# A decoder layer streamed from HBM: the second MLP matrix in 1 MB halves of 8 KB pieces instead of 2 MB units of 16 KB pieces

## The chip, the cores and the metric

The kernel runs on the 8 cores of one Trainium2 chip. Each core computes 64 of the 512 tokens and needs every weight, so each core reads the whole weight stream from HBM by itself; the cores exchange nothing. The metric is device time in microseconds of the slowest core.

## What is computed

One decoder layer in float32: a Conformer convolution mixer, then a squared-ReLU MLP, both RMSNormed and modulated by shift, scale and gate vectors that come from a conditioning vector `c` through a large matrix `ada_w`. The change is in the MLP alone.

```
mod = silu(c) @ ada_w + ada_b              # sh1, sc1, g1, sh2, sc2, g2, 2048 each
h = rms_norm(x, norm1_g) * (1 + sc1) + sh1
y = conformer_conv(h, ...)                 # 2048 -> 4096, GLU, causal depthwise conv 31, LayerNorm, swish, 2048 -> 2048
x = x + g1 * y
h = rms_norm(x, norm2_g) * (1 + sc2) + sh2
x = x + g2 * (square(relu(h @ w1)) @ w2)   # w1: 2048 x 8192, w2: 8192 x 2048
out = rms_norm(x, final_g)
```

## The kernel before, in words

**The stream.** The host lays all matrices out as `stream`, 136 units of 128 rows x 4096 float32 (2 MB, a row is 16 KB), in the order in which the kernel uses them (`stream_order`, L68): "ada" units (two vectors' rows of the transposed `ada_w`), "in" and "out" units (the convolution's matrices), then the MLP: 16 hidden blocks of 512 channels, each with two "up" units (L78, w1) and two "down" units (L80, L82, w2). Down units follow their block by one; the last six down units stand in a row. Eight "ada" units with the last gate come at the very end. There are 32 up and 32 down units. A down unit holds two chunks of 128 rows of w2: its row r is row r of the first chunk (8 KB), then row r of the second (8 KB).

**The slots.** SyncE (SP) alone issues the stream (L239 to L248), unit by unit, into `raw`, 7 slots of 2 MB. Ahead of unit n it waits until unit n - 7 is used up (`wait_used`, L221): for MLP units that is when DVE has made the low part of the unit's last piece (`wlo_done`). Each slot has a semaphore `raw_in`; `wait_unit` (L215) waits for 16 per unit that has come into the slot. The last eight units come in column parts of their own (L245 to L248): twelve DMAs of 1 MB, then smaller ones.

**Dealt rows.** `dealt` (L53) makes one DMA whose destination partition 4c + d reads source row 32d + c, so that rows next to each other in HBM go to partitions four apart. What comes out of a product with such a unit is unaffected where rows are the contraction; but then the other operand must be in the same order. For the down units that operand is the hidden layer.

**The MLP.** A unit is two pieces of 2048 columns (`PIECES`, L107). For each piece ACT writes the high part `whi` (`split_hi`, L426 to L431), DVE the rest `wlo` (`split_lo`, L729 to L733), both in a ring of 3, and PE multiplies each with the stationary operand: four 512-column matmuls per part (`products`, L358; `high`, L383; `low`, L397). The high and low parts of the activations stand side by side in the 128 columns of the stationary operand. Up pieces add up in a PSUM bank [tokens, 512 channels]. After the last up piece of a block ACT copies the bank to `hid_rows` (`copy_hidden`, L532 to L536, issued ahead of `split_hi` of the third piece after it); the copy reads the channels in dealt order and writes them one behind the other. PE turns the four groups of 128 channels with four matmuls (`turn_hidden`, L371), ACT and DVE make relu, square and the high and low parts (L538, L750, L755), and the result multiplies the down pieces, chunk k of a block with group k.

Of the kernel before, what the change touches and what calls it, by code (L numbers as in the profile page):

```python
# [23 lines left out]
ACT = mybir.ActivationFunctionType  # L24

P = 128
# [14 lines left out]
SLOTS = 7  # L41
PIECE = UNIT // 2
# [10 lines left out]
def dealt(rows):  # L53

    return rows.rearrange("(d c) n -> c d n", c=GROUPS)


def dealt_columns(row):

    return row.rearrange("t (i d c) -> t i c d", i=HC, c=GROUPS)  # L60


def in_order(row):

    return row.rearrange("t (i c d) -> t i c d", i=HC, c=GROUPS)


def stream_order():  # L68

    units = [("ada", (SC1 + k, SH1 + k)) for k in range(KC)]  # L70
    for b in range(IN_BLOCKS):
        units += [("in", b, 0), ("in", b, 1), ("ada", (G1 + 2 * b, G1 + 2 * b + 1))]
    k = 0
    for u, n in enumerate(ADA_BEFORE_OUT):
        units += [("ada", (SC2 + k + i, SH2 + k + i)) for i in range(n)] + [("out", u)]
        k += n
    for j in range(HB):
        units += [("up", j, 0), ("up", j, 1)]  # L78
        if 0 < j < HB - 2:
            units += [("down", j - 1, 0), ("down", j - 1, 1)]  # L80

    units += [("down", j, half) for j in range(HB - 3, HB) for half in range(2)]  # L82

    return units + [("ada", (G2 + k, G2 + k + 1)) for k in range(0, KC, ADA_PER_UNIT)]


UNITS = stream_order()
NU = len(UNITS)


TAIL_UNITS = KC // ADA_PER_UNIT
# [16 lines left out]
UP_LAST = {UNITS[u][1]: p for p, (u, _) in enumerate(PIECES) if UNITS[u][0] == "up"}  # L108

HID_AFTER = [4] * (HB - 1) + [7]  # L110

PARAMS = [("ada_b", 6 * KC), ("norm1_g", KC), ("norm2_g", KC), ("final_g", KC), ("b_in", 2 * KC), ("b_dw", KC),
          ("ln_g", KC), ("ln_b", KC), ("b_out", KC), ("w_dw", KC * TAPS), ("mask", HALO)]
# [6 lines left out]
def trunk_kernel(nc, x, c, par, stream, out):  # L120
    with ExitStack() as ctx:
        def sb(name, shape, dt=F32, scope=ctx):
            return scope.enter_context(nc.sbuf_tensor(name, shape, dt, align_bytes=64))

        def sem(name):
            return ctx.enter_context(nc.semaphore(name))
# [3 lines left out]
        with ExitStack() as early:  # L130
            xh = sb("xh", [P, KC, TH], scope=early)
            h = sb("h", [P, KC, TH], scope=early)
            u = sb("u", [P, KC, TH], scope=early)
# [17 lines left out]
        hid_rows = sb("hid_rows", [P, 2, N])  # L151
# [12 lines left out]
        ps = ctx.enter_context(nc.psum_tensor("ps", [P, 8, N], F32))  # L164
# [4 lines left out]
        UP_BANK, HID_TURN, FIN_TURN, FIN_BANK = (4, 5), (6, 7), (6, 7, 4, 5), 0  # L169
# [16 lines left out]
        raw_in = [sem(f"raw_in{i}") for i in range(SLOTS)]  # L186
# [16 lines left out]
        hid_copied, hid_turned, relu_done = sem("hid_copied"), sem("hid_turned"), sem("relu_done")  # L203
# [8 lines left out]
        def slot(unit):  # L212
            return raw[:, unit % SLOTS, :]

        def wait_unit(eng, unit):  # L215
            eng.wait_ge(raw_in[unit % SLOTS], 16 * (unit // SLOTS + 1))

        def index_of(kind, unit):
            return sum(UNITS[i][0] in kind for i in range(unit))
# [1 line left out]
        def wait_used(eng, unit):  # L221

            kind = UNITS[unit][0]
            if kind == "ada":
                eng.wait_ge(ada_used, ADA_PER_UNIT * (index_of(("ada",), unit) + 1))
            elif kind in ("in", "out"):
                eng.wait_ge(f32_used, index_of(("in", "out"), unit) + 1)
            else:
                eng.wait_ge(wlo_done, max(p for p, q in enumerate(PIECES) if q[0] == unit) + 1)
# [6 lines left out]
        block = ctx.enter_context(nc.Block())  # L236

        @block.sync
        def _(sp):  # L239
            for unit in range(NU):  # L240
                if unit >= SLOTS:
                    wait_used(sp, unit - SLOTS)
                if unit < NU - TAIL_UNITS:
                    sp.dma_start(slot(unit), dealt(stream[unit])).then_inc(raw_in[unit % SLOTS], 16)
                for i, (_, _, of, at, _, n) in enumerate(TAIL):  # L245
                    if of == unit:
                        sp.dma_start(slot(unit)[:, at:at + n], dealt(stream[unit][:, at:at + n])  # L247
                                     ).then_inc(tail_in[i], 16)  # L248
            for i, (a, b) in enumerate(STORES):
                sp.wait_ge(out_ready, i + 1)  # L250
                sp.dma_start(dealt(out[:, a * T:b * T]), normed[:, a:b, :].rearrange("p k t -> p (k t)")
                             ).then_inc(out_done, 16)
            sp.wait_ge(out_done, 16 * len(STORES))
# [162 lines left out]
        def _(act):  # L416
# [20 lines left out]
            for n in range(NB):  # L437
                ins = act.activation(cs[:, n * N:(n + 1) * N], ps[:, n, :], ACT.Silu)
# [25 lines left out]
            def copy_rows(b):  # L464
                act.wait_ge(f32_used, 2 * b + 2)
                if b >= 2:
                    act.wait_ge(in_turned, b - 1)
                act.activation(in_order(rows[0:TH, b % 2, :]), dealt_columns(ps[0:TH, IN_BANK[b % 2], :]), ACT.Copy).then_inc(rows_ready, 1)  # L468
# [35 lines left out]
            for n in range(NB):  # L504
                act.wait_ge(f32_used, 2 * IN_BLOCKS + ROW_UNITS + n + 1)
                if n >= 2:
                    act.wait_ge(y_turned, n - 1)
                act.activation(in_order(rows[0:T, n % 2, :]), dealt_columns(ps[0:T, n, :]), ACT.Copy).then_inc(y_rows, 1)  # L508
                if n >= 1:
                    act.wait_ge(x1_done, HC * n)  # L510
                    if n >= 3:
                        act.wait_ge(x1_summed, n - 2)
                    act.activation(square[:, (n - 1) % 2, :], x1[:, HC * (n - 1):HC * n, :].rearrange("p k t -> p (k t)"),
                                   ACT.Square).then_inc(x1_sq, 1)
# [17 lines left out]
            def copy_hidden(j):  # L532
                act.wait_ge(piece_used, UP_LAST[j] + 1)
                if j >= 2:
                    act.wait_ge(hid_turned, j - 1)
                act.activation(in_order(hid_rows[:, j % 2, :]), dealt_columns(ps[:, UP_BANK[j % 2], :]), ACT.Copy).then_inc(hid_copied, 1)  # L536

            def hidden_hi(j):  # L538
                act.wait_ge(hid_turned, j + 1)
# [10 lines left out]
            copy_before = {q + 3: j for j, q in UP_LAST.items()}  # L550
            high_before = {q + HID_AFTER[j]: j for j, q in UP_LAST.items()}
            for p in range(WS, len(PIECES)):
# [54 lines left out]
        def _(dve):  # L607
# [152 lines left out]

            square_before = {q + HID_AFTER[j]: j for j, q in UP_LAST.items()}
            low_before = {q + HID_AFTER[j] + 1: j for j, q in UP_LAST.items()}
            for p in range(WS, len(PIECES)):
# [17 lines left out]
            def tail_product(t, column):  # L781
                _, _, unit, at, lo, n = TAIL[t]
                dve.wait_ge(tail_in[t], 16)
                product(column, slot(unit)[:, at:at + n], n, lo)
# [92 lines left out]
```

## Time and profile before

| | us |
|---|---|
| median of 3 runs | 855.4 (854.52 to 856.4) |
| the profiled execution | 855.22 |
| its span, slowest core (4) | 853.4 |
| spans of the eight cores | 848.5 to 853.4 |
| busy: PE, DVE, ACT | 541.7, 642.5, 327.2 |

The span is the time from the first to the last instruction of the slowest core; 1.8 us of the execution's time lie outside it. The profile cuts the span in 40 slices; a digit is the busy share in tenths, 9 being 90% or more. DMA there is the mean busy share of the core's 16 DMA engines.

### The profile page before, as it was taken

The page shows a single profiled execution, that of the slowest core. Times are in us where ns is not written, and L with a number is a line of the kernel's source. Part 1 is how long each engine was busy: PE and PEld are TensorE (multiplying, and loading weights), DVE is VectorE, ACT ScalarE, POOL GpSimd, SP SyncE. Part 2 cuts the span into 40 slices and gives each one's busy share as a digit, 9 for nine tenths or more (in the row PEclk, how much of TensorE's full clock was granted, in tenths as well). Part 3 has the DMA queues.
Part 4 walks back from the last instruction along what each step waited for, and adds up shares of the span by engine and source line. Part 5 has one row for each costly group of instructions (what it writes and reads, how often), then busy time and mean ns, then how long its engine had stood idle before and what let it go on. Part 6 is the DMA issues. An engine that isn't in the chain of part 4 may idle for free.

```text
span 853.4 us, 5450 instructions; the slowest of 8 cores (848.5 to 853.4 us)
## 1 busy us (share of the span) xinstructions
PE 541.7 (63%) x1800; PEld 306.7 (36%) x1800; DVE 642.5 (75%) x980; ACT 327.2 (38%) x373; POOL 0.7 (0%) x6
## 2 busy tenths in 40 slices
PE   4200068798983544467778888787777778777722
PEld 2100023333431111113456665554454455555511
DVE  0796725989999995445388888777777777877797
ACT  2221100000001400000367877667666666676422
POOL 0000000000000000000000000000000000000000
PEclk9999999999996577769789999999999998999955
DMA  8999999999999999999999999999999999999994
GB/s 269 342 343 349 341 345 337 341 348 339 346 340 338 343 349 345 347 342 343 347 339 347 347 337 346 335 348 344 347 343 347 345 342 342 349 344 342 343 327 158
DMA packets 22350, 287.26 MB, mean 337 GB/s; under 512 B 2481, under 2 KB 3121, under 8 KB 4401
## 3 DMA queue, kind: packets, MB, share of 16 engines
q1 hardware_dynamic: 22032, 285.75, 97.3%
q10 hardware_dynamic: 290, 1.17, 0.5%
q8 instruction: 14, 0.23, 0.1%
q14 instruction: 14, 0.11, 0.0%
HBM read 286.38 MB, written 0.52 MB: 336 GB/s over the span
## 4 chain that ended last, share of the span: by engine, by line
DMA 57%; DVE 26%; PE 7%; ACT 4%; SPq 3%; issue 2%; ACTq 0%; DVEq 0%
DMA raw<-stream 55%; DVE wlo L732 10%; DVE raw L623 8%; PE ps L258 7%; DVE conv L670 6%; ACT whi L431 3%; SPq L247 3%; DMA xh<-x 2%; ACT relu L543 0%; DVE h L746 0%; DVE conv L667 0%; DVE hid L758 0%; DVE u L654 0%; DVE normed L740 0%; DVE h L643 0%
## 5 line engine op out<-in xcount | busy, mean ns | idle before, releaser
L732 DVE TENSOR_TENSOR wlo<-raw,whi 128x2048 fp32r<-128x2048 f32 x128 | 288.1, 2289 | 74.0 <-ACT whi L431 73.6
L431 ACT ACTIVATE whi<-raw 128x2048 fp32r<-128x2048 f32 x128 | 239.4, 1906 | 87.8 <-DMA raw<-stream 83.1
L623 DVE SCALAR_TENSOR_TENSOR raw<-raw,cs 128x2048 f32<-128x2048 f32 (+2 forms) x102 | 216.3, 2162 | 57.9 <-DMA raw<-stream 57.9
L258 PE MATMUL ps<-raw,h 128*94 128x512 f32 x256 | 120.3, 622 | 108.0 <-DMA raw<-stream 108.0
L258 PE MATMUL ps<-raw,z 128*64 128x512 f32 x128 | 73.4, 731 | 54.0 <-DMA raw<-stream 47.4
L258 PEld LDWEIGHTS ps<-raw,h 128*94 128x94 f32 x256 | 41.8, 169 | 175.3 <-issue 166.3
L258 PE MATMUL ps<-wlo,hid 128*128 128x512 f32 x256 | 79.4, 433 | 37.1 <-DVE wlo L732 35.5
L670 DVE SCALAR_TENSOR_TENSOR conv<-u,pr,conv 128x64 f32<-128x64 f32 x480 | 94.7, 279 | 0.0
L258 PE MATMUL ps<-wlo,h 128*128 128x512 f32 x256 | 77.9, 427 | 23.2 <-DVE wlo L732 20.7
L258 PE MATMUL ps<-whi,h 128*128 128x512 f32 x256 | 74.4, 414 | 12.9 <-DVE h L746 6.7
L258 PE MATMUL ps<-whi,hid 128*128 128x512 f32 x256 | 74.1, 412 | 10.8 <-ACT whi L431 10.8
L258 PEld LDWEIGHTS ps<-wlo,hid 128*128 128x128 f32 x256 | 45.7, 196 | 69.0 <-DVE wlo L732 62.2
L258 PEld LDWEIGHTS ps<-wlo,h 128*128 128x128 f32 x256 | 45.6, 195 | 53.8 <-DVE wlo L732 46.7
L258 PEld LDWEIGHTS ps<-whi,h 128*128 128x128 f32 x256 | 49.6, 199 | 29.4 <-ACT whi L431 11.2
L258 PEld LDWEIGHTS ps<-raw,z 128*64 128x64 f32 x128 | 20.1, 167 | 102.6 <-issue 52.4
L258 PEld LDWEIGHTS ps<-whi,hid 128*128 128x128 f32 x256 | 46.6, 193 | 27.7 <-ACT whi L431 11.0
L508 ACT ACTIVATE rows<-ps 64x512 f32<-64x512 f32 x4 | 2.4, 591 | 116.9 <-PE ps L258 116.9
L468 ACT ACTIVATE rows<-ps 94x512 f32<-94x512 f32 x8 | 4.7, 593 | 85.4 <-PE ps L258 85.4
L455 ACT ACTIVATE modb<-mod,b1p,pr 128x1 f32<-128x1 f32 x16 | 6.2, 387 | 69.7 <-DVE raw L623 69.7
L258 PE MATMUL ps<-conv,ones 128*128 128x94 f32 (+1 forms) x64 | 13.0, 369 | 26.7 <-ACT conv L481 18.0
L258 PE MATMUL ps<-relu,ones 128*128 128x64 f32 x32 | 10.7, 437 | 28.2 <-ACT relu L564 28.2
L475 ACT ACTIVATE gate<-ps,pr 128x94 f32<-128x94 f32 x16 | 4.6, 336 | 52.7 <-PE ps L258 52.7
(77 smaller groups left out, 244.0 us busy)
## 6 DMA issues: line engine op xcount, KB each, us to landing
raw<-stream SPq DMA_DIRECT2D x128, 2048.0 KB, 34.9
raw<-stream SPq DMA_DIRECT2D x12, 1024.0 KB, 33.3
raw<-stream SPq DMA_DIRECT2D x7, 512.0 KB, 28.5
xh<-x ACTq DMA_DIRECT2D x1, 752.0 KB, 15.7
out<-normed SPq DMA_DIRECT2D x2, 192.0 KB, 2.3
pr<-par ACTq DMA_DIRECT2D x1, 383.0 KB, 23.5
raw<-stream SPq DMA_DIRECT2D x1, 256.0 KB, 19.9
raw<-stream SPq DMA_DIRECT2D x2, 128.0 KB, 16.4
```

What stands on the lines that cost most here:

```text
L247: sp.dma_start(slot(unit)[:, at:at + n], dealt(stream[unit][:, at:at + n])).then_inc(tail_in[i], 16)
L258: return pe.matmul(to, stationary, moving, start=first, stop=last, skip_group_check=True)
L431: act.activation(whi[:, p % WS, :], slot(unit)[:, lo:lo + PIECE], ACT.Copy).then_inc(whi_done, 1)
L455: act.activation(modb[:, SC1 + k:SC1 + k + 1], mod[:, SC1 + k:SC1 + k + 1], ACT.Identity, scale=col("norm1_g", k), bias=b1p[:, k:k + 1]).t ...
L468: act.activation(in_order(rows[0:TH, b % 2, :]), dealt_columns(ps[0:TH, IN_BANK[b % 2], :]), ACT.Copy).then_inc(rows_ready, 1)
L475: ins = act.activation(gate[:, b % 2, i, :], turned(TURN_BANK[b % 2], 4, TH)[:, 2 + i, :], ACT.Sigmoid, bias=col("b_in", KC + 2 * b + i))
L508: act.activation(in_order(rows[0:T, n % 2, :]), dealt_columns(ps[0:T, n, :]), ACT.Copy).then_inc(y_rows, 1)
L623: dve.scalar_tensor_tensor(source, source, 1.0, cs[:, at:at + n], ALU.mult, ALU.mult, accum_out=mod[:, column:column + 1]).then_inc(ada_us ...
L670: ins = dve.scalar_tensor_tensor(acc, src, tap, acc, ALU.mult, ALU.add)
L732: dve.tensor_tensor(wlo[:, p % WS, :], slot(unit)[:, lo:lo + PIECE], whi[:, p % WS, :].bitcast(F32), ALU.subtract).then_inc(wlo_done, 1)
```

## The change

Each down unit comes as two DMAs. Half m takes rows 64m to 64m + 63 of the unit, 1 MB in one run, and sees them as 128 rows of 8 KB: row 2r is the first chunk's part, row 2r + 1 the second's. They are dealt to the 128 partitions of piece m. Both DMAs add 16 to the slot's semaphore, and `landings` counts how much each unit's reader must wait for. So a piece no longer holds one chunk of w2 but half the rows of both; the copy of the hidden block places the channels to match, in four copies of 128 columns instead of one of 512. The number of bytes, of matmuls and of waits for units is the same.

```diff
+def hidden_columns(row, half, m):
+    return row.rearrange("t (h g m d c) -> t h m c g d", h=2, g=2, m=2, d=4)[:, half, m]
+
+def hidden_chunk(row, i):
+    return row[:, i * P:(i + 1) * P].rearrange("t (c g d) -> t c g d", g=2, d=4)
...
+def landings(unit):
+    return sum(32 if UNITS[u][0] == "down" else 16 for u in range(unit % SLOTS, unit + 1, SLOTS))
...
         def wait_unit(eng, unit):
-            eng.wait_ge(raw_in[unit % SLOTS], 16 * (unit // SLOTS + 1))
+            eng.wait_ge(raw_in[unit % SLOTS], landings(unit))
...
-                if unit < NU - TAIL_UNITS:
+                if UNITS[unit][0] == "down":
+                    for m in range(2):
+                        block = stream[unit][m * P // 2:(m + 1) * P // 2].rearrange("r (g n) -> (r g) n", g=2)
+                        sp.dma_start(slot(unit)[:, m * PIECE:(m + 1) * PIECE], dealt(block)
+                                     ).then_inc(raw_in[unit % SLOTS], 16)
+                elif unit < NU - TAIL_UNITS:
                     sp.dma_start(slot(unit), dealt(stream[unit])).then_inc(raw_in[unit % SLOTS], 16)
...
-                act.activation(in_order(hid_rows[:, j % 2, :]), dealt_columns(ps[:, UP_BANK[j % 2], :]), ACT.Copy).then_inc(hid_copied, 1)
+                for half in range(2):
+                    for m in range(2):
+                        ins = act.activation(hidden_chunk(hid_rows[:, j % 2, :], 2 * half + m),
+                                             hidden_columns(ps[:, UP_BANK[j % 2], :], half, m), ACT.Copy)
+                ins.then_inc(hid_copied, 1)
```

## Rows read from the trace of the kernel before

**Rows 1.** The page: span, busy time, DMA share and GB/s in 40 slices
```profile
span 853.4 us, 5450 instructions; the slowest of 8 cores (848.5 to 853.4 us)
PE 541.7 (63%) x1800; PEld 306.7 (36%) x1800; DVE 642.5 (75%) x980; ACT 327.2 (38%) x373; POOL 0.7 (0%) x6
...
DMA  8999999999999999999999999999999999999994
GB/s 269 342 343 349 341 345 337 341 348 339 346 340 338 343 349 345 347 342 343 347 339 347 347 337 346 335 348 344 347 343 347 345 342 342 349 344 342 343 327 158
```

**Rows 2.** The page: the stream's queue, and its 1 MB issues (KB each, us to landing)
```profile
q1 hardware_dynamic: 22032, 285.75, 97.3%
...
raw<-stream SPq DMA_DIRECT2D x12, 1024.0 KB, 33.3
```

**Rows 3.** The page: the chain that ended last, by engine
```profile
DMA 57%; DVE 26%; PE 7%; ACT 4%; SPq 3%; issue 2%; ACTq 0%; DVEq 0%
```

**Rows 4.** Table by stage, core 4: length, PE, PEld, DVE, ACT, POOL, clock, DMA share, GB/s
```profile
520.00:560.00 40.00, 32.55 (x122) 21.86 (x120) 32.03 (x18) 29.27 (x19) 0.00 (x0) 0.96 0.99 339
600.00:640.00 40.00, 29.77 (x119) 19.37 (x117) 29.89 (x16) 26.45 (x20) 0.00 (x0) 1.00 0.99 344
640.00:680.00 40.00, 30.76 (x116) 19.69 (x116) 30.73 (x18) 26.40 (x17) 0.00 (x0) 1.00 1.00 348
```

**Rows 5.** SP's 2 MB issues (L244): duration in ns, and us from issue to landing
```profile
L244 SPq DMA_DIRECT2D raw<-stream x128: 534/535/1301, 0.7 to 759.4; - x128
...
DMA to landing us min/median/max: 11.6/34.9/47.9
```

**Rows 6.** Table by stage, cores 0 and 3: the long stretch and the closing one
```profile
core 0: us, PE busy (x) PEld busy (x) DVE busy (x) ACT busy (x) POOL busy (x), PEclk, DMA share, GB/s
40.00:780.00 740.00, 491.33 (x1641) 271.47 (x1642) 571.21 (x890) 291.00 (x292) 0.00 (x0) 0.93 1.00 344
792.00:820.00 28.00, 15.90 (x73) 12.19 (x71) 25.44 (x27) 11.02 (x28) 0.00 (x0) 0.74 1.00 350
...
core 3: us, PE busy (x) PEld busy (x) DVE busy (x) ACT busy (x) POOL busy (x), PEclk, DMA share, GB/s
40.00:780.00 740.00, 493.28 (x1636) 275.16 (x1636) 569.81 (x891) 289.43 (x290) 0.00 (x0) 0.92 1.00 343
792.00:820.00 28.00, 14.99 (x72) 11.05 (x72) 24.97 (x25) 10.62 (x26) 0.00 (x0) 0.82 0.99 344
```

**Rows 7.** DMA view, core 4: packets from 755 to 783, then from 792 to 820 us
```profile
DMA packets 657, 9.58 MB, mean 342 GB/s; under 512 B 72, under 2 KB 72, under 8 KB 72
...
DMA packets 1318, 9.66 MB, mean 345 GB/s; under 512 B 147, under 2 KB 147, under 8 KB 147
```

**Rows 8.** Table by stage, core 4: from 820 to 835 us
```profile
820.00:835.00 15.00, 3.62 (x11) 2.68 (x12) 13.27 (x19) 4.14 (x18) 0.00 (x0) 0.50 0.99 322
```

**Rows 9.** DMA view, issues from 430 to 440 us: us to landing last
```profile
raw<-stream SPq DMA_DIRECT2D x1, 2048.0 KB, 20.2
```

**Rows 10.** ACT's groups from 605.9 to 654.4 us: busy, mean ns, idle before
```profile
L431 ACT ACTIVATE whi<-raw 128x2048 fp32r<-128x2048 f32 x16 | 29.9, 1906 | 14.3 <-DMA raw<-stream 14.3
L536 ACT ACTIVATE hid_rows<-ps 128x512 f32<-128x512 f32 x2 | 1.1, 574 | 0.0
...
L543 ACT ACTIVATE relu<-ps 128x256 f32<-128x256 f32 x2 | 0.8, 384 | 1.9 <-PE ps L258 1.9
```

**Rows 11.** Timeline of DVE, then ACT, from 512 to 521 us: start, length
```profile
510.61 8.89 DVE L732 TENSOR_TENSOR wlo<-raw,whi 128x2048 fp32r<-128x2048 f32 x4
...
514.18 0.60 ACT L536 ACTIVATE hid_rows<-ps 128x512 f32<-128x512 f32 x1 [0.22 <-PE ps L258]
514.67 1.91 ACT L431 ACTIVATE whi<-raw 128x2048 fp32r<-128x2048 f32 x1
```

**Rows 12.** SP's issues of the last units (L247), and us to landing
```profile
L247 SPq DMA_DIRECT2D raw<-stream x22: 534/1638/7607, 766.5 to 829.3; - x22
...
DMA to landing us min/median/max: 15.5/32.0/35.7
```

## The prediction

> **What bounds the kernel now.** I read the page first, then the chain of waits, the table by stage, the DMA issues, and last the closing stretch, because its loads already look like the ones that the change makes.
>
> The page [rows 1] shows the 16 DMA engines busy in nine tenths or more of every slice but the first and the last, moving 335 to 349 GB/s, while DVE is busy 75% and ACT 38% of the 853.4 us. The stream's queue holds 97.3% of the engines' time and 285.75 MB [rows 2]. The chain that ended last runs over DMA for 57% [rows 3]; the rest is mostly the start and places where a slot of `raw` was waited for while six others were still coming in. The table by stage [rows 4] says the same of the MLP: DMA share 0.99 to 1.00 at 339 to 348 GB/s, DVE busy at most 32.0 of 40 us. A 2.097 MB unit at 344 GB/s takes 6.1 us, so a hidden block of four units takes 24.4 us, and no engine needs that long. A load lands a median 34.9 us after its issue [rows 5]: 34.9 x 344 GB/s = 12 MB, 5.7 of the seven slots, are always queued. So the time is bytes divided by rate, and a change pays only through the **rate**, or by letting the queue run thin. No byte is removed here.
>
> **The change part by part.**
>
> *The loads.* 32 of the 136 units are "down" units, 32 x 2.097 = 67.1 MB, which at 344.1 GB/s (mean of the eight cores from 40 to 780 us, 343 to 345 each; [rows 6] has the core with the highest closing rate and the one with the lowest) is 195.0 us. Each comes as two DMAs of 128 pieces of 8 KB where it was one of 128 pieces of 16 KB; each DMA's source is one solid megabyte, and neighbouring partitions' pieces that stood 512 KB apart stand 256 KB apart. The trace does not show this very form, but it shows the nearest one. From about 790 us on, the last "ada" units come in as DMAs of 1 MB [rows 2] in 128 pieces of 8 KB (every other 8 KB of the source). The DMA view of 792 to 820 us [rows 7] has 1318 - 147 = 1171 pieces in 9.66 MB, 8.2 KB each, against 585 in 9.58 MB just before, so twice the pieces and twice the small completion writes (147 against 72) for the same bytes. The rate there is 344 to 350 GB/s on the eight cores, mean 346.8, against 344.1 over the long stretch [rows 6]. Taken as it stands, the down units would need 67.1 / 346.8 = 193.5 us, 1.5 us less. But stretches of 40 us of plain 16 KB units scatter from 339 to 348 by themselves on one core [rows 4], so 0.8% may be no effect at all. I take half, 0.75 us gained. The bounds: at best core 0's 350 GB/s [rows 6], 191.7 us, 3.3 us gained; at worst the 322 GB/s that core 4 shows from 820 to 835 us, where the pieces are 4 KB and shorter [rows 8], 208.4 us, 13.4 us lost. My value lies near the first because the 8 KB row is the near one, the 4 KB row the far one.
>
> A rule speaks against the change. The Trainium skill (SBUF — State Buffer, The DMA setup-cost knee) gives each transfer about 2 us that do not scale with bytes and asks for the largest single transfer when DMA-bound. If those 2 us stood in line, 32 more DMAs would cost an estimated 64 us. The closing stretch disagrees: 1 MB loads, several of them queued at once, run at no lower rate than 2 MB ones, so that cost is overlapped and I leave it out.
>
> *SP's issues.* 32 more instructions of 0.535 us [rows 5] are 17 us of a queue that otherwise only waits for slots. The second half of a unit is issued 0.55 us later than now; with 20 us of queue even where it is thinnest [rows 9], nobody sees it. Everything else that SP issues after it (the next unit) waits for a later slot anyway. Cost 0. The two halves count on one semaphore and every reader waits for both, so no reader starts earlier either: gain 0.
>
> *ACT's copies.* One copy of 128x512 from PSUM, 574 ns, becomes four of 128x128. The row for 128x256 is 384 ns [rows 10]; a line through both gives (574 - 384) / 256 = 0.74 ns per column and 289 ns for 128 columns, so 4 x 289 = 1.16 us, +0.58 us for each of 16 blocks, 9.3 us of ACT in all. The bounds are +0 (the same number of elements, overlapped) and +1.8 us (each quarter as dear as the whole). The strided read is of the same kind as now. Behind the copy on ACT stands the hi part of a piece, for which PE and DVE wait. In the steady stretch ACT idles 14.3 us in two blocks waiting for DMA ahead of these [rows 10], which covers either value. The tight place is the catch-up from 440 to 522 us, where DVE sets the pace. There the copy starts at 514.18, the hi part behind it ends at 516.58, and DVE takes it up only when it is free, at 510.61 + 3 x 2.2 = 517.3 [rows 11]: 0.7 us of cover for 0.58. PE's turning waits for a later piece anyway. With the cover gone (+1.8) four blocks lose 1.1 us each, 4.4 us of catching up, out of a queue 20 us deep [rows 9]. DMA stays busy, cost 0. The new order of the inner channels costs no instruction elsewhere: transposes, ReLU, square and products keep their shapes.
>
> *The end.* The last DMA, the gates and the final norm are untouched.
>
> **Sum:** 855.22 us of the profiled execution, span 853.4 and 1.8 around it, -0.75 for the loads, 0 for SP, 0 for ACT: 854.5. The median of the runs shown, 855.4, stands 0.2 above this execution, so I put 854.6. A difference of 0.2%, 1.7 us, is about what a measurement of this kernel can tell from no change.
>
> **The rivals.**
>
> *A, the denser reads really are faster.* The bound would be HBM's way of serving 16 engines at once, and reading one solid megabyte in pieces half as far apart suits it better. For it: all eight cores are level with or above their own long-run rate in the closing stretch, by 1 to 6 GB/s; the DMA engines are "busy" at 344 GB/s with 16 KB pieces, so their limit is outside them. Against it: those pieces were not denser, and the surplus is within the scatter. At 350 GB/s the time is 855.4 - 3.3 = 852.1 us. The Trainium skill (DMA: Bandwidth & Descriptors, Latency and other measured facts) reports copies between HBM tensors that slow down as the pitch between partitions' rows grows through powers of two; by that rule halving 512 KB is a gain, and the trace neither shows nor excludes it, having one pitch alone. The same page puts a core's share of HBM at about 358 GB/s; at that figure the down units would take an estimated 187.5 us, 7.5 us less.
>
> *B, slower: the queue's room for pieces.* An issue of SP takes 0.535 us with 16 KB pieces but a median 1.64 and up to 7.6 us in the closing stretch [rows 5, 12]: SP is held while it issues, as if the rings held a limited number of pieces. With 8 KB pieces the queue reaches that number at half the bytes. In mixed blocks (half of the units are "up", 16 KB) it would not bind: an engine has 8 pieces and a completion write of each DMA, so a unit of either kind is 9 or 18 entries and 5.7 units are 77; in the closing stretch, at a median 32.0 us to landing [rows 12], 11 MB or 10.5 loads of 1 MB were queued, 94 entries, when SP was held (51 with 16 KB pieces, when it was not). It would bind from about 740 us, where six down units stand in a row ahead of the "ada" ones. If the faster DMA engines then run dry, the rate there falls as it does from 820 us on, to 322 GB/s [rows 8]: six units, 12.6 MB, in 39.1 instead of 36.6 us, +2.5 us, 857.9 us; over all down units it would be +13.4, 868.8. It decides when the DMA share falls below 0.99. Against it: from 792 to 820 us SP was held and the share stayed at 0.99 to 1.00 [rows 6].
>
> *C, nothing changes in how the loads run.* If the DMA engines already cut pieces finer than the trace shows, the rate stays at 344 and the time at 855.4. It belongs to my own case.
>
> **How the numbers follow.** The base case (rate unchanged up to some 0.8% better on down units) 0.45; A, a gain over 1.7 us, 0.36; B or a lower rate of 8 KB pieces in the mixed queue 0.19. The range should leave out 2 in 10: down to 850.6, past A at 350 GB/s by 1.5 us, up to 858.4, past B's local form but not its wide one. The likeliest case alone spans 853.8 to 856.5.
>
> **What would show it.** The stream's queue should have some 4600 more packets (32 units x 128 pieces and 32 x 16 completion writes). The steady stretch 545 to 765 us reads 343 to 346 GB/s if I am right, 347 or more under A, with share still 1.00; under B the share drops and SP's issues of down halves take over 1 us. The hid_rows copies should be 64 of about 0.29 us. Block-to-block distance, 24.4 us now, gives the same answer without the GB/s. I am wrong if DVE or ACT becomes what SP waits for longest with a DMA share below 0.99, or if only the closing 60 us change length.

## The result, and the profile after

The changed kernel takes 856.87 us (median of 15 runs, 855.95 to 858.36), the kernel before 855.99 in the same sessions (15 runs, 854.16 to 856.61). The ratio is 1.0017, 95% interval 1.0011 to 1.0024: **0.17% slower**, 1.5 us (0.9 to 2.1). The forecast was 854.6 us, a little faster. Of the 2.3 us between it and the median, 0.6 are that the kernel before itself now takes 855.99 us, not 855.4; the rest is the forecast gain that did not come and the loss that did. The profiled execution took 857.48 us.

The page of the kernel after: span, busy time, DMA share and GB/s in 40 slices, the stream's queue, the chain by engine, the 1 MB issues.

```profile
span 855.6 us, 5530 instructions; the slowest of 8 cores (852.7 to 855.6 us)
PE 592.1 (69%) x1800; PEld 344.0 (40%) x1800; DVE 642.1 (75%) x980; ACT 330.3 (39%) x421; POOL 0.7 (0%) x6
...
DMA  9999999999999999999999999999999999999994
GB/s 279 345 345 351 344 349 344 343 332 342 345 347 342 347 348 347 330 343 347 345 346 349 329 341 344 342 349 346 328 346 346 349 340 319 345 347 347 347 317 140
...
q1 hardware_dynamic: 26640, 285.75, 97.4%
...
DMA 50%; PE 24%; DVE 17%; ACT 5%; SPq 3%; issue 1%; ACTq 0%; DVEq 0%
...
raw<-stream SPq DMA_DIRECT2D x76, 1024.0 KB, 31.6
```

Against [rows 1] DVE's busy time is the same, ACT's 3.1 us more, the span 2.2 us more. PE is busy 592 instead of 542 us and takes 24% of the chain, but that is its clock: this core was granted 0.791 on average in this execution, 0.903 before. Core 0, granted 0.911, spans 855.3 us, as much as this one's 855.6, so the clock is not what made the kernel longer. The queue has 26640 - 22032 = 4608 more packets ([rows 2]), as counted ahead, for the same 285.75 MB at the same busy share. So the same bytes took longer.

The table by stage of the kernel after, cores 0 and 3; it answers to [rows 6].

```profile
40.00:780.00 740.00, 490.69 (x1636) 269.30 (x1636) 568.37 (x889) 292.84 (x338) 0.00 (x0) 0.93 1.00 342
792.00:820.00 28.00, 16.17 (x78) 11.79 (x76) 25.31 (x25) 11.42 (x26) 0.00 (x0) 0.86 1.00 347
...
40.00:780.00 740.00, 498.22 (x1636) 279.82 (x1636) 569.07 (x891) 291.91 (x338) 0.00 (x0) 0.91 1.00 343
792.00:820.00 28.00, 14.62 (x72) 10.55 (x70) 24.85 (x24) 10.64 (x25) 0.00 (x0) 0.83 1.00 340
```

Where [rows 6] had 344 and 343 GB/s there are 342 and 343. In these two executions the rate falls where down units stream. Two rows by stage from 545 to 765 us, cores 0 and 4, before:

```profile
545.00:765.00 220.00, 166.59 (x651) 110.42 (x650) 168.15 (x91) 144.87 (x100) 0.00 (x0) 0.99 1.00 345
...
545.00:765.00 220.00, 169.31 (x647) 112.28 (x648) 167.30 (x91) 144.10 (x100) 0.00 (x0) 0.98 1.00 344
```

and after:

```profile
545.00:765.00 220.00, 166.00 (x646) 109.53 (x647) 166.88 (x91) 145.84 (x127) 0.00 (x0) 0.99 1.00 342
...
545.00:765.00 220.00, 182.28 (x648) 127.35 (x648) 167.68 (x91) 145.83 (x126) 0.00 (x0) 0.81 1.00 341
```

The mean of the eight cores in this stretch fell from 344.6 to 342.0 GB/s; from 40 to 440 us, where both kernels load the same, it is 344.1 and 343.8. DMA share is 1.00 in each row: no engine ran dry.

ACT's copies and SP's issues of the down halves in the kernel after (duration min/median/max in ns):

```profile
L560 ACT ACTIVATE hid_rows<-ps x64: 253/278/297, 437.6 to 768.0; 128x128 f32<-128x128 f32 x64
```

```profile
L263 SPq DMA_DIRECT2D raw<-stream x64: 534/604/3432, 401.0 to 761.3; - x64
...
DMA to landing us min/median/max: 14.9/31.2/37.1
```

And its 2 MB issues:

```profile
L266 SPq DMA_DIRECT2D raw<-stream x96: 534/535/844, 0.7 to 721.8; - x96
...
DMA to landing us min/median/max: 11.4/32.9/47.8
```

### The profile page after: what moved, and what is told of

Read it like the earlier page. It is cut to its first block, busy times and chain, and to the rows that moved or that the text cites. A ratio compares the mean times of both kernels' runs of the same rounds, so it can differ in the third digit from the quotient of the medians.

```text
span 855.6 us, 5530 instructions; the slowest of 8 cores (852.7 to 855.6 us)
## 1 busy us (share of the span) xinstructions
PE 592.1 (69%) x1800; PEld 344.0 (40%) x1800; DVE 642.1 (75%) x980; ACT 330.3 (39%) x421; POOL 0.7 (0%) x6
## 3 DMA queue, kind: packets, MB, share of 16 engines
q1 hardware_dynamic: 26640, 285.75, 97.4%
## 4 chain that ended last, share of the span: by engine, by line
DMA 50%; PE 24%; DVE 17%; ACT 5%; SPq 3%; issue 1%; ACTq 0%; DVEq 0%
DMA raw<-stream 48%; PE ps L280 24%; DVE raw L649 7%; DVE wlo L758 5%; ACT whi L453 4%; DVE conv L696 3%; DMA xh<-x 2%; SPq L269 2%; SPq L263 1%; ACT relu L569 0%; DVE h L772 0%; DVE normed L766 0%; DVE h L669 0%; ACT conv L463 0%; DVE centred L723 0%
## 5 line engine op out<-in xcount | busy, mean ns | idle before, releaser
L280 PE MATMUL ps<-raw,h 128*94 128x512 f32 x256 | 139.2, 706 | 88.7 <-DMA raw<-stream 88.7
L280 PE MATMUL ps<-wlo,hid 128*128 128x512 f32 x256 | 85.7, 463 | 27.9 <-DVE wlo L758 27.6
L280 PE MATMUL ps<-wlo,h 128*128 128x512 f32 x256 | 85.5, 462 | 16.3 <-DVE wlo L758 15.1
L280 PE MATMUL ps<-whi,hid 128*128 128x512 f32 x256 | 83.3, 454 | 8.1 <-ACT whi L453 7.8
L280 PE MATMUL ps<-whi,h 128*128 128x512 f32 x256 | 81.6, 448 | 9.1 <-DVE h L772 5.6
L280 PEld LDWEIGHTS ps<-wlo,hid 128*128 128x128 f32 x256 | 51.7, 221 | 56.8 <-DVE wlo L758 49.7
L280 PEld LDWEIGHTS ps<-wlo,h 128*128 128x128 f32 x256 | 51.4, 220 | 43.9 <-DVE wlo L758 37.1
L280 PEld LDWEIGHTS ps<-whi,h 128*128 128x128 f32 x256 | 55.7, 223 | 24.7 <-issue 7.2
L280 PEld LDWEIGHTS ps<-whi,hid 128*128 128x128 f32 x256 | 53.4, 222 | 26.7 <-ACT whi L453 10.8
L280 PEld LDWEIGHTS ps<-fold,hid_rows 128*128 128x128 f32 x160 | 24.1, 222 | 2.6 <-issue 1.2
## 6 DMA issues: line engine op xcount, KB each, us to landing
raw<-stream SPq DMA_DIRECT2D x96, 2048.0 KB, 32.9
```

The source lines that it names most:

```text
L280: return pe.matmul(to, stationary, moving, start=first, stop=last, skip_group_check=True)
```

## The experiments

All times are ratios to the kernel before on the same chip. The last columns are means over the eight cores of one profiled execution, in GB/s: a stretch ahead of the MLP, as a measure of the execution itself, and the steady stretch of the MLP. One execution's rate scatters: e3 and e7 load the same pieces as the kernel before and read 343.5 and 342.6 from 545 to 765 us, where it reads 344.6. So a difference of 1 or 2 GB/s in this column means little by itself, and the ratios carry the argument.

| kernel | ratio (95% interval) | 40 to 440 | 545 to 765 |
|---|---|---|---|
| before | 1 | 344.1 | 344.6 |
| changed | 1.0017 (1.0011 to 1.0024) | 343.8 | 342.0 |
| e1_column_halves | 1.0024 (1.0015 to 1.0033) | 343.4 | 341.4 |
| e3_four_copies | 1.0007 (0.9998 to 1.0016) | 343.3 | 343.5 |
| e4_deal_16 | 1.2427 (1.2402 to 1.2451) | 337.8 | 234.1 |
| e6_tiny_loads | 1.0020 (1.0011 to 1.0030) | 343.5 | 342.3 |
| e7_plain_16k | 1.0008 (0.9999 to 1.0017) | 343.8 | 342.6 |
| e8_plain_8k_one_dma | 1.0039 (1.0027 to 1.0052) | 343.3 | 341.5 |
| e9_plain_8k_two_dmas | 1.0032 (1.0019 to 1.0045) | 343.8 | 341.4 |
| e5_all_mlp_halves | 1.0048 (1.0034 to 1.0062) | 343.8 | 340.0 |
| a1_changed | 1.0023 (1.0014 to 1.0032) | 343.4 | 341.9 |
| a2_column_halves | 1.0027 (1.0016 to 1.0037) | 343.6 | 342.1 |
| e11_quarters | 1.0197 (1.0183 to 1.0211) | 342.3 | 334.0 |
| e12_pairs | 1.0295 (1.0274 to 1.0317) | 330.5 | 339.1 |
| f1_six_slots | 1.0051 (1.0025 to 1.0077) | 336.0 | 340.0 |
| f2_plain_4k_one_dma | 1.0095 (1.0075 to 1.0114) | 338.4 | 334.5 |
| f3_deal_64 | 1.0002 (0.9985 to 1.0018) | 338.9 | 340.6 |
| f4_two_at_a_time | 1.0014 (0.9998 to 1.0031) | 337.5 | 339.3 |

The four f kernels ran on a chip where the kernel before took 868.25 us; their rates are to be held against each other.

**1. One part alone: addresses, copies, DMAs.** e1_column_halves cuts the down units in two DMAs of 8 KB pieces without the denser addresses and without the new copies:

```diff
+                if UNITS[unit][0] == "down":
+                    for m in range(2):
+                        sp.dma_start(slot(unit)[:, m * PIECE:(m + 1) * PIECE],
+                                     dealt(stream[unit][:, m * PIECE:(m + 1) * PIECE])
+                                     ).then_inc(raw_in[unit % SLOTS], 16)
```

> The kernel before, with each down unit as two DMAs of 128 pieces of 8 KB, each every other 8 KB of the unit's 2 MB (the form of the closing loads), so with the change's count of DMAs and pieces but the old spread of addresses and one copy on ACT. Theory P (each further piece or DMA costs the DMA engines): the stretch 545 to 765 us reads about 342 GB/s as in the changed kernel, 344.6 before, and the time is 0.1 to 0.3% longer. Theory A (the denser addresses are what HBM serves more slowly): 344 to 345 GB/s and no change, within 0.1%.

It is 0.24% slower, as theory P has it, a price for each further piece or DMA. The changed kernel and this one, together on one chip:

> The changed kernel itself, on one chip with a2_column_halves. Both have the same number of DMAs and of 8 KB pieces; this one's lie denser in HBM and its copy is in four. Theory P: 0.15 to 0.25% slower than the kernel before, equal to a2 within the intervals. If the denser addresses help a little (theory A reversed), it lies 0.05 to 0.1% under a2.

> e1_column_halves once more, as the partner of a1_changed on the same chip: down units as two DMAs of every other 8 KB. 0.2 to 0.25% slower than the kernel before by theory P.

0.23 and 0.27%, intervals almost wholly shared. The pieces at the new places cost what they cost at the old ones; a gain from density, if there is one, is too small to see.

e3_four_copies makes the copies alone:

```diff
-                act.activation(in_order(hid_rows[:, j % 2, :]), dealt_columns(ps[:, UP_BANK[j % 2], :]), ACT.Copy).then_inc(hid_copied, 1)
+                for i in range(HC):
+                    ins = act.activation(hid_rows[:, j % 2, i * P:(i + 1) * P].rearrange("t (c d) -> t c d", c=GROUPS),
+                                         ps[:, UP_BANK[j % 2], i * P:(i + 1) * P].rearrange("t (d c) -> t c d", c=GROUPS),
+                                         ACT.Copy)
+                ins.then_inc(hid_copied, 1)
```

> The kernel before with the loads untouched and only the copy of the hidden block in four copies of 128 columns. Theories P and A both expect no change: ratio 1.000 within 0.0007, 344 to 345 GB/s from 545 to 765 us. Theory C (ACT's longer copies hold the consumers and so the slots) expects 0.1 to 0.2% slower with landing to issue distances shorter.

1.0007 with an interval that holds 1: no effect shown, none above 0.16%. a2, which has one copy, loses all that the changed kernel loses, so the copies are not needed to explain it.

e6_tiny_loads adds DMAs that carry nothing:

```diff
+                if UNITS[unit][0] == "down":
+                    for m in range(2):
+                        at = 4 * (2 * index_of(("down",), unit) + m)
+                        sp.dma_start(tiny[:, at:at + 4], par[0:16, at:at + 4]).then_inc(tiny_in, 16)
```

> The kernel before plus two DMAs of 16 pieces of 16 bytes behind each down unit: 64 further DMAs with 1024 tiny pieces and 1024 completion writes, no further large piece. If the 32 added DMAs with their completion writes were the price of the change (theory D), this one costs at least twice as much, 3 us or 0.35%, and lowers the rate from 545 to 765 us by 5 GB/s or so. If the price is per large piece (P) or of addresses (A), under 0.1%.

0.20% (0.11 to 0.30), between the two expectations: 64 DMAs of almost no bytes are not free. It does not say whether the DMA or its 16 tiny pieces and 16 completion writes are what costs. The next set tells apart the large pieces and the DMAs of the change itself.

**2. Pieces against DMAs.** Three kernels with down units in plain order, and a plain copy of the hidden block to match. The first is one DMA of 16 KB pieces. The second leaves a gap of 32 bytes between the two halves of a row in the slot, so each row is two pieces, still one DMA. The third issues the same pieces as two DMAs.

```diff
+GAP = 16
...
-        raw = sb("raw", [P, SLOTS, UNIT])
+        raw = sb("raw", [P, SLOTS, UNIT + GAP])
...
+            at = (UNIT + GAP) // 2 if UNITS[unit][0] == "down" and lo else lo
...
+                if UNITS[unit][0] == "down":
+                    both = raw[:, unit % SLOTS, :].rearrange("p (m n) -> p m n", m=2)[:, :, 0:PIECE]
+                    sp.dma_start(both, stream[unit].rearrange("p (m n) -> p m n", m=2)
+                                 ).then_inc(raw_in[unit % SLOTS], 16)
```

> The base of a set of three. The kernel before with down units not dealt: one DMA of 128 pieces of 16 KB, partition p reading row p, and a plain copy of the hidden block. It only serves as the measure of the next two; whatever plain order costs by itself, it costs all three. A rate clearly under 344 GB/s from 545 to 765 us would say that the order of the source rows matters to the stream.

> As e7_plain_16k, but the slot's second half stands 64 bytes further on, so that each row is cut in two pieces of 8 KB while the unit stays one DMA with one set of 16 completion writes. Theory P (price per piece): 0.15 to 0.25% slower than e7 and 2 to 3 GB/s less from 545 to 765 us. Theory D (price per DMA): as e7, within 0.07% and 1 GB/s.

(`GAP` is 16 floats, and half of them stand ahead of the second half: it is moved by 32 bytes, not by the 64 of this expectation.) The third against the second:

```diff
-                    both = raw[:, unit % SLOTS, :].rearrange("p (m n) -> p m n", m=2)[:, :, 0:PIECE]
-                    sp.dma_start(both, stream[unit].rearrange("p (m n) -> p m n", m=2)
-                                 ).then_inc(raw_in[unit % SLOTS], 16)
+                    for m in range(2):
+                        sp.dma_start(piece(unit, m * PIECE), stream[unit][:, m * PIECE:(m + 1) * PIECE]
+                                     ).then_inc(raw_in[unit % SLOTS], 16)
```

> As e8_plain_8k_one_dma with the same pieces at the same places, but issued as two DMAs for each unit, 32 more DMAs and 512 more completion writes. Theory P: as e8. Theory D: 0.15 to 0.25% slower than e8 and 2 to 3 GB/s less from 545 to 765 us.

Packets of the three kernels, from the DMA part of each page. e7_plain_16k:

```profile
DMA packets 22350, 287.26 MB, mean 336 GB/s; under 512 B 2481, under 2 KB 3121, under 8 KB 4401
```

e8_plain_8k_one_dma:

```profile
DMA packets 26446, 287.26 MB, mean 334 GB/s; under 512 B 2481, under 2 KB 3121, under 8 KB 4401
```

e9_plain_8k_two_dmas:

```profile
DMA packets 26958, 287.26 MB, mean 335 GB/s; under 512 B 2993, under 2 KB 3633, under 8 KB 4913
```

The count under 512 B is that of the completion writes: unchanged from the first to the second, 512 more in the third. The time goes 1.0008, 1.0039, 1.0032. The step of 0.31%, more than the 0.15 to 0.25% expected, comes with 4096 pieces and no DMA. The 32 more DMAs add nothing that shows: -0.07%, uncertain by some 0.18%, which leaves room for the 0.1% that half of e6's loss would be. This is the experiment that names the cause: **the cut of 16 KB pieces in two**. The gap is not what costs, as e1 and a2 have none and lose 0.24 and 0.27%. By the fixed 2 us per transfer of the Trainium skill (SBUF — State Buffer, The DMA setup-cost knee) the step from the second to the third would be an estimated 64 us if the transfers paid it one after the other; queued as they are here, they do not. (Plain order itself lost at most 0.17%.)

**3. The dose.** e5_all_mlp_halves does to up units what e1 does to down units: 8192 pieces more.

```diff
-                if UNITS[unit][0] == "down":
+                if UNITS[unit][0] in ("up", "down"):
```

> The dose doubled: as e1_column_halves, but up units too come as two DMAs of 8 KB pieces, so 64 more DMAs and 8192 more pieces than before. If the price goes with pieces or DMAs, twice that of e1: 0.4 to 0.5% slower and 338 GB/s from 545 to 765 us. If it is a matter of mixing loads of two sizes in one queue (theory M), less than e1, about as before.

0.48% (0.34 to 0.62), twice e1's 0.24 (0.15 to 0.33).

The trace keeps a record of each piece with its time on its DMA engine. All eight cores of the kernels before and after, one more kernel for 32 KB:

```
piece       count    shortest  mean (ns)
before
 4 B        19856       7         9.0    completion writes
 4096 B      7168     156       207.3
 8192 B     12456     307       375.4
16384 B    131184     608       759.4
after
 8192 B     77990     307       378.5
16384 B     98416     608       764.0
e12_pairs
32768 B     56320    1211      1567.5
```

The shortest times grow by 151 ns from 4 to 8 KB and by 301 from 8 to 16, so there is a fixed part of 5 to 6 ns under them; at the tenth percentile (159, 309, 611) it is 7 to 9. One piece of 16 KB cut in two costs 2 x 309 - 611 = 7 ns more. The changed kernel has 4096 / 16 = 256 more pieces per DMA engine, 1.8 us, and 32 more completion writes of 9 ns, 0.3 us: 2.1 us, where 1.5 (0.9 to 2.1) and, in a1, 2.0 (1.2 to 2.7) were measured. From e7 to e8 the records ask for 1.8 us; measured are 2.7, uncertain by some 1.3. e5 should cost 512 x 7 + 64 x 9 ns = 4.2 us and cost 4.1 (2.9 to 5.3). e6 should cost 64 tiny pieces and 64 completion writes, 1.1 us, and cost 1.7 (0.9 to 2.6). The Trainium skill (DMA: Bandwidth & Descriptors, Why small descriptors are slow (HBM only)) tells of a fixed overhead per packet inside the engine, some three cycles, which at the 850 MHz that the page gives for the fabric would be an estimated 3.5 ns; the records here ask for about twice that. One thing stays unexplained: in the mean, two 8 KB pieces (757 ns) are no longer than one of 16 KB (764) of the same execution. The price shows only in the total. The means cannot settle it: from 545 to 765 us a 16 KB piece takes 757 ns before, but 760 in e3 and 762 in e7, where the pieces are the same. So it is shown that the cut costs; that it costs 7 ns for each piece is a reading of the shortest records that fits these totals, and no more.

**4. Is it the piece, or the queue's room?** Quarters in four DMAs, 4 KB pieces:

```diff
+                    for m in range(4):
+                        sp.dma_start(slot(unit)[:, m * UNIT // 4:(m + 1) * UNIT // 4],
+                                     dealt(stream[unit][:, m * UNIT // 4:(m + 1) * UNIT // 4])
+                                     ).then_inc(raw_in[unit % SLOTS], 16)
```

> The kernel before with each down unit as four DMAs of 128 pieces of 4 KB: 12288 more pieces and 96 more DMAs than before, three times what the change adds. Theory P with a constant price per piece: three times the loss of a2, 0.6 to 0.75% slower, and some 337 GB/s from 545 to 765 us. If small pieces are dearer still, over 1%.

1.97%, far more than three times e1's loss. Its issues of down quarters:

```profile
L250 SPq DMA_DIRECT2D raw<-stream x128: 535/1296/11943, 404.4 to 795.6; - x128
...
DMA to landing us min/median/max: 8.8/21.6/35.5
```

These land in 21.6 us, and the 2 MB loads between them, issued from 545 to 765 us, in 28.5, before 36.2: the queue holds less. So the rival "B" of the prediction was worth two runs. f2_plain_4k_one_dma has equally many 4 KB pieces and no more DMAs than before; f1_six_slots changes no piece. f2 against e8, then f1 against the kernel before:

```diff
-                    both = raw[:, unit % SLOTS, :].rearrange("p (m n) -> p m n", m=2)[:, :, 0:PIECE]
-                    sp.dma_start(both, stream[unit].rearrange("p (m n) -> p m n", m=2)
+                    both = raw[:, unit % SLOTS, :].rearrange("p (m n) -> p m n", m=4)[:, :, 0:UNIT // 4]
+                    sp.dma_start(both, stream[unit].rearrange("p (m n) -> p m n", m=4)
```

```diff
-SLOTS = 7
+SLOTS = 6
```

> Down units as one plain DMA each, but in 4 KB pieces (gaps of 16 bytes in the slot): 12288 more pieces than e7_plain_16k and no more DMAs. Theory P with 8 ns per piece and DMA engine (the shortest records of 4, 8 and 16 KB pieces are 159, 309 and 611 ns) asks for 768 x 8 ns = 6 us over e7, some 0.8% over before. If the 2% of e11_quarters come from the queue's room for pieces (theory B), it is 2% here too, since this has as many pieces queued per byte; if from the number of DMAs and SP's issues, 0.8%.

> The kernel before with six slots instead of seven, so the same pieces and DMAs with 2 MB less queued. If thinner queues as such lower the rate (rival B of the prediction: the change's queue held 1.5 to 3 us less in front of a load), this is slower by at least as much as the change, 0.2%. If only the pieces count (theory P), within 0.1%.

f2 lost 0.95% (0.75 to 1.14), 8.2 us; with plain order's 0.7 us taken off, 7.5. By the records 3 more pieces for each of 16 KB cost 4 x 159 - 611 = 25 ns, 256 x 25 ns = 6.4 us. Its issues:

```profile
L255 SPq DMA_DIRECT2D raw<-stream x32: 562/1551/11957, 405.5 to 783.0; - x32
...
DMA to landing us min/median/max: 22.3/34.4/40.2
```

The 34.4 us look like a queue as full as before, but they count from the start of the issue, and SP is held within it, up to 12 us at a time. Counted from the end of the issue, from 545 to 765 us, f2's down loads take 32 to 33 us to land and its up loads 27 to 28 (medians of the eight cores), where before it is 35.4 to 35.8. So this queue is thinner too, and the rate, 334.5 GB/s, could be its doing; f1 speaks against that, as below. The 2% of e11 need more than pieces: 16.9 us against 6.4 and 0.9 for completion writes. It has 96 more DMAs and the thinner queue; which of these costs the other 9 or 10 us is open.

f1's time came out as B had it, not as P had it: 0.51% (0.25 to 0.77). But four of its twelve executions took 877 to 879 us and the others 869 to 873, and the profiled one, 878.9 us, is the longest. Two of its cores:

```profile
core 0: us, PE busy (x) PEld busy (x) DVE busy (x) ACT busy (x) POOL busy (x), PEclk, DMA share, GB/s
40.00:440.00 400.00, 232.53 (x566) 92.52 (x567) 294.62 (x740) 48.88 (x124) 0.00 (x0) 0.83 0.99 337
600.00:780.00 180.00, 137.07 (x525) 90.78 (x525) 138.53 (x76) 119.13 (x81) 0.00 (x0) 0.98 1.00 341
...
core 4: us, PE busy (x) PEld busy (x) DVE busy (x) ACT busy (x) POOL busy (x), PEclk, DMA share, GB/s
40.00:440.00 400.00, 228.62 (x558) 89.75 (x559) 290.86 (x731) 47.82 (x121) 0.00 (x0) 0.84 1.00 333
600.00:780.00 180.00, 138.42 (x521) 93.51 (x520) 134.85 (x72) 115.33 (x80) 0.00 (x0) 0.95 1.00 335
```

Cores 4 and 5 were slow in every stretch (the two spans of 877 us). The other six hold 341 to 343 GB/s from 545 to 765 us, where f3 and f4 have 338 to 342, though f1's loads land in 30 to 31 us and not in 36. So a queue thinner by 6 us does not lower the rate where down units stream, and f2's 334.5 is best explained by its pieces. Where f1 loses its time is open: from 40 to 440 us its eight-core mean is 336.0 GB/s, f3's and f4's are 338.9 and 337.5, but that is one execution of each.

For the cut in two itself, e7 and e8 answer B. Their loads issued from 545 to 765 us, e7 first:

```profile
raw<-stream SPq DMA_DIRECT2D x36, 2048.0 KB, 36.3
...
raw<-stream SPq DMA_DIRECT2D x36, 2048.0 KB, 36.5
```

SP's issues of down units in e8 take a median 563 ns, so SP is hardly held. The queue is as deep as in e7 and before (36.2), and e8 still loses 0.31% against e7. In the changed kernel the 2 MB loads of that stretch take 36.7 us and the halves 32.9. B is not needed for the loss.

**5. The other direction, and what addresses can do.** If pieces cost, larger ones should pay. e12_pairs lays two units side by side and loads them as one DMA of 32 KB pieces, in three pairs of every seven slots:

```diff
+                if paired:
+                    at = unit % SLOTS
+                    both = stream[unit:unit + 2].rearrange("u p w -> (u p w)").rearrange("(p w) -> p w", p=P)
+                    sp.dma_start(raw[:, at:at + 2, :].rearrange("p s w -> p (s w)"), dealt(both)
+                                 ).then_inc(raw_in[at], 16)
+                    continue
```

> The change turned round: three of every two pairs of seven units (slots 0 and 1, 2 and 3, 4 and 5) are laid out side by side in the stream and come as one DMA of 128 pieces of 32 KB; the seventh and the last eight stay as before. Some 6900 pieces fewer than before. Theory P with the price found so far (about 2 us per 4096 pieces): 3 to 3.5 us or 0.4% faster, 347 GB/s or more. Against it stands that slots come free two at a time, so that the queue is about a unit thinner; if it runs dry in the catch-up from 440 us on, the gain is lost. If the trace still counts pieces of 16 KB (DMA engines cut at that size), no gain.

It is 2.95% slower, against my expectation, though its queue has 14112 packets instead of 22032, so the pieces were 32 KB. By stage, on its slowest core, and its paired issues:

```profile
60.00:100.00 40.00, 0.00 (x0) 0.00 (x0) 35.33 (x33) 8.36 (x24) 0.00 (x0) 1.00 1.00 335
620.00:680.00 60.00, 48.19 (x172) 34.99 (x171) 44.49 (x25) 38.44 (x27) 0.00 (x0) 0.86 0.99 332
```

```profile
raw<-stream SPq DMA_DIRECT2D x55, 4096.0 KB, 31.8
```

Part of the loss is a queue that ran thin (share 0.94 from 260 to 320 us on this core). But from 60 to 100 us, with share 1.00, it moves 335 GB/s, where that core has 344 before, and the 32 KB pieces average 1567.5 ns, 3% more than two of 16 KB. Two of its features were tried alone: f4_two_at_a_time keeps every DMA and waits for two slots, f3_deal_64 gives down units its step of 1 MB between neighbouring partitions' pieces (the copy of the hidden block is reordered to match).

```diff
-                if unit >= SLOTS:
+                paired = unit % SLOTS < SLOTS - 1 and unit < NU - TAIL_UNITS
+                if unit >= SLOTS and not (paired and unit % SLOTS % 2 == 1):
                     wait_used(sp, unit - SLOTS)
+                    if paired:
+                        wait_used(sp, unit + 1 - SLOTS)
```

```diff
+                if UNITS[unit][0] == "down":
+                    sp.dma_start(slot(unit), stream[unit].rearrange("(d c) n -> c d n", c=64)
+                                 ).then_inc(raw_in[unit % SLOTS], 16)
```

> The kernel before with the same DMAs, but SP waits for two slots of a pair before it issues the two loads, as e12_pairs must. If the thinner queue explains e12, 2 to 3% slower with a DMA share under 1 somewhere; if it is the 32 KB pieces or their step, under 0.5%.

> The kernel before with down units dealt in 64 groups of 2 rows: still one DMA of 16 KB pieces, neighbouring partitions' pieces 1 MB apart, as in e12_pairs. If the step between source pieces is what cost e12 its 3%, this is 1 to 2% slower (a quarter to a half of its bytes have that step). If it is not the step, within 0.2% of before.

f4 shows 0.14% (-0.02 to 0.31), f3 0.02% (-0.15 to 0.18); f3 gives the step to 32 of 136 units only, e12 to 110. So taking two slots at a time explains little of the 2.95%, and the step nothing in down units. What is left is the length of the piece itself, or the step in the other units; that was not separated. The sum over the records fails here: 2 x 611 - 1213 = 9 ns saved on 440 pieces per engine would be 4 us gained. No version here beats the kernel before.

e4_deal_16 was meant to show the new addresses with the old pieces (again with the copy to match):

```diff
+                if UNITS[unit][0] == "down":
+                    sp.dma_start(slot(unit), stream[unit].rearrange("(d c) n -> c d n", c=16)
+                                 ).then_inc(raw_in[unit % SLOTS], 16)
```

> The kernel before with down units still one DMA of 128 pieces of 16 KB, but dealt in 16 groups of 8 rows instead of 32 of 4: neighbouring partitions' pieces stand 256 KB apart and the engines' 16 KB apart, as in the change. Theory A: 342 GB/s from 545 to 765 us and 0.1 to 0.3% slower. Theory P: 344 to 345 GB/s and no change.

```profile
40.00:440.00 400.00, 234.05 (x573) 92.96 (x573) 296.35 (x743) 53.48 (x128) 0.00 (x0) 0.84 1.00 337
545.00:765.00 220.00, 139.79 (x392) 96.82 (x393) 102.45 (x54) 87.50 (x60) 0.00 (x0) 0.73 1.01 215
```

24% slower; its executions scatter from 1063 to 1090 us. In the profiled one, 1081 us, this core has 215 GB/s in the MLP and the mean of the eight is 234. As a test of the step it failed: dealing in 16 groups of 8 also changes which partitions lie together in a group, 8 where it was 4, so the destination side moved too. That this is what costs was not tested. With 64 groups of 2 (f3) and 32 of 4 there is no loss. a1 against a2 is the clean test of the addresses.

## Why the prediction was wrong, point by point

- **What bounds the kernel** was right: bytes over rate, DMA share 1.00 before and after, the loss in the rate alone.
- **The loads** is the step that failed. I took 344 to 350 GB/s from 792 to 820 us [rows 6, 7] as the price of 8 KB pieces and booked a gain of 0.75 us; the runs say a loss of about 2. The window was the right form of load but far too short a measure. Kernels with the very same closing loads show it at 343.9 (after), 343.1 (e3), 340.5 (e1) and 338.3 (a1), where this execution had 346.8: one window of 28 us in one execution moves by more than the 2.7 GB/s over the mean that I was weighing. Over one execution each of the kernels before and after, e1, e3, e5 to e9, a1 and a2 its mean is 341.5 GB/s, where the same eleven have 343.6 from 40 to 440 us: the same row, averaged, points the right way. I noted the scatter on one core and then took half of the surplus all the same. The trace of before also held a hint of the price: its short records of 8 and 16 KB pieces (309 and 611 ns at the tenth percentile) miss a clean doubling by 7 ns, and 256 pieces per engine times 7 ns, with the completion writes, is 2.1 us.
- **The rule on large transfers** (the Trainium skill: SBUF — State Buffer, The DMA setup-cost knee) was set aside rightly as a cost of 2 us per DMA in line (e9). It speaks of the size of a transfer, and the runs show the size of the piece: e8 keeps the 2 MB transfers and loses 0.31% against e7. The largest transfers here, the 4 MB of e12, did not help: it is 2.95% slower.
- **SP's issues** cost nothing that shows, as said, though SP is held in mixed blocks more than I reckoned (L263: median 604, up to 3432 ns).
- **ACT's copies**: 64 of 278 ns, 289 were forecast; +0.54 us per block and no effect resolved. Right.
- **Rival A** (denser reads are faster): not seen, a1 within 0.1% of a2. **Rival B** had the right sign, but a mechanism and a place that the runs do not bear out: e8 loses with a queue as deep as before, the rate is down from 545 to 765 us at DMA share 1.00, and from 765 to 790 us, inside the stretch where B had it fall, the eight-core mean is 346 GB/s, before 342. **Rival C** (no change): the interval, 0.9 to 2.1 us slower, excludes it, and the 4096 further pieces are in the trace. "A lower rate of 8 KB pieces in the mixed queue", which I had put in one line under B without a price, is what happened. The time lay inside the range; the side was wrong.

## What to carry to other kernels

In this stream, bound by DMA with a deep queue, cutting 16 KB pieces in two cost some 2 us for 256 further pieces per DMA engine, in three placements of the pieces alike (a1, a2, e8). 32 more DMAs added nothing that could be resolved; what 96 more cost is open (e11). The shortest records of each piece size, multiplied by the pieces per engine, gave the size of the loss for 8 KB and, roughly, for 4 KB pieces, and failed for 32 KB ones, so such a sum is a first estimate to be measured. It is still better than the rate of a short window of one execution, which moves by several GB/s from one execution to the next, more than the effect.

## What the hardware showed that I had not expected

- A stream mostly of 32 KB pieces ran more slowly than one of 16 KB: 335 against 344 GB/s on one core with all engines busy (e12, 60 to 100 us). Their step of 1 MB between neighbours was not tried apart from their length in those units.
- The grouping of a load's partitions can cost a quarter of the time: 16 groups of 8 took the stretch where half the units are so dealt to 234 GB/s, 32 groups of 4 and 64 of 2 did not (e4, f3). The cause was not tried further.
- 4 KB pieces in four DMAs cost 2%, as many in one DMA, in plain order, 0.95% (e11, f2).
